# Gate/up weights of four experts loaded ahead of their down weights in a streamed mixture-of-experts kernel

### What is the reference?

```python
def moe_ffn(x, ...):                       # 256 tokens, D = 1024
    scores = sigmoid(xt @ router_w)        # 64 experts, the best 8 per token
    ...
    def step(acc, blk):
        tok, wt, e = blk
        xs = xt[tok]
        hdn = silu(xs @ w_gate[e]) * (xs @ w_up[e])      # two 1024 x 256 weights
        y = (hdn @ w_down[e]).astype(float32) * wt[:, None]   # 256 x 1024
        return acc.at[tok].add(y), None
```

### What does the change do?

In groups 8, 11, 12, 24 and 25 the gate/up parts of all four experts are issued first, then their four down parts. The six pairs of experts of these groups that came whole (numbers 18, 24, 26, 28, 52 and 54 and the one after each) come in parts. Group 25 no longer runs by pairs: it waits for the gate/up weights of all four and runs the four together. The counts that TensorE waits for (`DOWNS`) follow from `WHOLE`.

```diff
-WHOLE = frozenset((16, 18, 22, 24, 26, 28) + tuple(range(34, 56, 2)))
+WHOLE = frozenset((16, 22, 34, 36, 38, 40, 42, 44, 46, 48, 50))
 DOWNS = down_counts()
 GATE_UP = ("gu", "gu_rest")
+GATE_UPS_FIRST = (8, 11, 12, 24, 25)
...
                 for q in range(fourth + 2, TAIL, 2):
+                    if IN_GROUP[q] in GATE_UPS_FIRST:
+                        if q > STARTS[IN_GROUP[q]]:
+                            continue
+                        weights, others = weights_of(q), weights_of(q + 2)
+                        gate_ups(q, weights)
+                        gate_ups(q + 2, others)
+                        down_parts(q, weights)
+                        down_parts(q + 2, others)
+                        continue
                     weights = weights_of(q)
                     if q in WHOLE:
...
-                                 rest_at=KC // 4 if g == IN_GROUP[RESIDENT] else KC // 2, by_pairs=g == GROUPS - 1)
+                                 rest_at=KC // 4 if g == IN_GROUP[RESIDENT] else KC // 2)
```

### Where does the old version spend its time?

The page is one execution under the profiler, slowest core; times in us unless marked ns, Lnnn a source line. Parts: engine busy times, 40 slices in busy tenths (PEclk is TensorE's granted clock), DMA queues, the critical chain, the costliest instruction groups (busy, mean ns, idle before and its releaser), DMA issues.

```text
span 1213.0 us, 15268 instructions
## 1 busy us (share of the span) xinstructions
PE 1175.4 (97%) x5904; PEld 598.5 (49%) x5904; DVE 513.5 (42%) x1186; ACT 259.5 (21%) x470; POOL 1.0 (0%) x11
## 2 busy tenths in 40 slices
PE   9999999989899999999999999999798999999998
PEld 7866444434354444444645564444253444444344
DVE  4797423212222222226888783323122222222247
ACT  1513111111111111112412322111011111112122
POOL 0000000000000000000000000000000000000000
PEclk9999999989899999999999999999898999999999
DMA  9977999999999999999735588999999999999991
GB/s 379 412 302 293 388 411 430 426 422 420 423 427 430 430 430 428 420 421 420 303 139 207 217 346 322 404 425 428 427 432 413 428 428 428 431 432 418 421 407 36
DMA packets 44809, 461.11 MB, mean 380 GB/s; under 512 B 6977, under 2 KB 7490, under 8 KB 10178
## 3 DMA queue, kind: packets, MB, share of 16 engines
q1 hardware_dynamic: 41616, 456.61, 90.3%
q10 hardware_dynamic: 3122, 3.52, 0.8%
HBM read 459.07 MB, written 1.05 MB: 379 GB/s over the span
## 4 chain that ended last, share of the span: by engine, by line
PE 87%; DMA 9%; DVE 2%; issue 1%; SPq 0%; ACT 0%; ACTq 0%; DVEq 0%
PE ps L617 84%; DMA weights<-in_experts 9%; PE ps L725 1%; PE ps L872 1%; PE ps L879 1%; DMA xT<-in_xt 0%; DVE x_lo L1737 0%; PE ps L1167 0%; DVE x_res L1943 0%; DVE x_res L1640 0%; DVE z L1942 0%; DVE sorting L1718 0%; DVE scratch L1632 0%; DVE z L1632 0%; DVE z L1651 0%
## 5 line engine op out<-in xcount | busy, mean ns | idle before, releaser
L617 PE MATMUL ps<-weights,xT 128*64 128x512 f32 (+2 forms) x1944 | 479.4, 609 | 7.9 <-issue 5.4
L617 PE MATMUL ps<-weights,scratch 128*64 128x512 f32 (+3 forms) x1168 | 309.7, 584 | 0.9 <-DVE scratch L1819 0.8
L617 PEld LDWEIGHTS ps<-weights,xT 128*64 128x64 f32 (+2 forms) x1944 | 157.2, 136 | 220.8 <-issue 212.3
L617 PEld LDWEIGHTS ps<-weights,scratch 128*64 128x64 f32 (+2 forms) x1168 | 110.1, 143 | 128.3 <-issue 125.5
L617 PE MATMUL ps<-scratch,xT 128*64 128x512 f32 (+1 forms) x320 | 152.0, 630 | 19.8 <-DMA weights<-in_experts 10.4
L1814 DVE TENSOR_TENSOR scratch<-scratch,ps 128x256 f32<-128x256 f32 x56 | 23.6, 421 | 328.4 <-ACT scratch L1228 328.4
L1831 DVE SCALAR_TENSOR_TENSOR y_lo<-ps,slot_weight,y_hi 128x512 fp32r<-128x512 f32 x112 | 84.1, 751 | 153.1 <-ACT y_hi L1228 153.1
L1228 ACT ACTIVATE y_hi<-ps,slot_weight 128x512 fp32r<-128x512 f32 x112 | 77.0, 687 | 267.9 <-PE ps L617 267.9
L1228 ACT ACTIVATE scratch<-ps 128x256 f32<-128x256 f32 (+2 forms) x74 | 29.9, 404 | 447.4 <-PE ps L617 430.5
L1228 ACT ACTIVATE xT<-ps 128x512 f32<-128x512 f32 x132 | 77.4, 597 | 78.1 <-PE ps L617 59.1
L617 PE MATMUL ps<-onehot,x_hi 128*128 128x256 f32 x448 | 93.7, 294 | 0.0
(11 more groups left out here) (212 smaller groups left out, 792.9 us busy)
## 6 DMA issues: line engine op xcount, KB each, us to landing
weights<-in_experts SPq DMA_DIRECT2D x54, 3072.0 KB, 22.2
weights<-in_experts SPq DMA_DIRECT2D x114, 1024.0 KB, 12.3
weights<-in_experts SPq DMA_DIRECT2D x22, 2048.0 KB, 13.9
scratch<-in_experts SPq DMA_DIRECT2D x14, 3072.0 KB, 16.8
scratch<-in_experts SPq DMA_DIRECT2D x14, 1024.0 KB, 10.4
weights<-in_pgate SPq DMA_DIRECT2D x8, 1024.0 KB, 25.8
weights<-in_wkv SPq DMA_DIRECT2D x8, 1024.0 KB, 26.0
weights<-in_win SPq DMA_DIRECT2D x7, 1024.0 KB, 19.6
```

The lines of the kernel that those rows point to most:

```text
L617: return nc.tensor.matmul(out, lhsT, rhs, start=first, stop=last, skip_group_check=shared_bank)
```

### How long did it take before?

| | |
|---|---|
| time, median of 3 runs | 1214.84 us (1213.79 to 1216.08) |
| the profiled execution's own time | 1214.67 us |
| its span in the profile | 1213.0 us |
| TensorE matmul busy | 1175.4 us (97%) |
| TensorE idle until a load of expert weights landed | 12.9 us in 5 waits, longest 5.1 |
| TensorE idle with no releaser recorded ("issue") | 14.8 us in 4 waits, longest 4.9 |
| DMA moved | 461.11 MB, mean 380 GB/s |
| whole experts: issue to landing, median | 22.2 us |

### What was expected?

The prediction took the weight stream to bound the kernel where the change acts. About -1.5 us from group 25 run together and +1.6 us from parts summed to no change: 1215.0 us, range 1208.5 to 1220.5.

### Faster or slower?

Run time went up by 0.82%.

The changed kernel took 1225.19 us as the median of four runs (1224.54 to 1226.33), the kernel before beside it 1215.46 us. The ratio is 1.0082, with a 95% interval of 1.0069 to 1.0094: 9.7 us slower. The profiled execution has a span of 1222.8 us, where before it was 1213.0.

The account below looks back on a forecast made before the run.

Parts of the forecast that it names:

- The weight stream bounds the kernel: From group 8 to the end of layer 1's experts, DMA engines always busy (share 1.00 to 1.01) at 421 to 429 GB/s.
- The change moves bytes in a full queue: Where the change acts, it only reorders loads in a queue that stays full, and removes no bytes.
- Waits at the groups of four shrink and come back later: Groups 8 and 12 wait less (2.56 us, products 8.77 against 7.07 us); TensorE waits later, at group 25.
- TensorE would wait for the stream at group 25: TensorE runs ahead of a stream that ends no sooner, so it waits at group 25; last gate/up lands at 1128.
- Running group 25's four experts together gains up to 1.5 us a layer: Group 25: pairs ended at 1136.6, four together at 1135.1; layer 0 keeps perhaps 1 us, layer 1 0.55 us.
- The term that was set against the cost of the parts: The gain from running group 25's four experts together, about -1.5 us in the sum.
- Smaller transfers cost about 0.8 us a layer: Twelve experts a layer in parts at 421 not 429 GB/s cost 1.7 us a layer; half counted, 0.8 us.
- The way to slower that was named: TensorE idles 5 us or more ahead of group 25; low clock 1.7 us, parts 1.7 us: 3.4 us a layer, 1221.6 us.

### Why was the prediction wrong?

The forecast was no change, 1215.0 us, with 1220.5 as the upper end of the range; the kernel took 1225.19 us. The main cause: in group 12 the new order put two downs that could go at once behind two gate/ups that had to wait for group 11. The loads are issued by one engine in program order, so the downs waited 23 us (issued at 299 instead of 276 us), the DMA engines ran out of work and fell to 78 GB/s for four microseconds, and group 13 came 5.0 us later in layer 0 and 6.2 us later in layer 1 to its end, counted from group 10. TensorE was busy without a break in the pairs of experts behind it, and 10.0 of these 11.2 us still stood behind the last experts. With the order of group 12 alone put back the kernel took 1217.53 us instead of 1225.19; with that one group changed alone it took 1224.00, against 1215.89 before.

**The weight stream bounds the kernel: right in the main.** From group 8 on, the long stretches of the kernel before showed the DMA engines busy all the time at 421 to 429 GB/s, and the changed kernel still streams at 429 through the pairs. The Trainium skill (HBM Reference, Specifications (TRN2)) gives about 425 GB/s for a core that streams alone; the trace agrees with its 429. Under such a bound a hole in the stream is lost time: in layer 0 some 4.6 us of data were missing against the kernel with group 12's order put back, and the trace is 5.0 us later behind the hole. Not all of the loss is the late data itself. Counted from the down products of group 10, group 13's gate/up products began 3.3 us later in layer 0 and 3.5 us later in layer 1. Behind that wait they took 8.82 and 9.77 us instead of 7.09, with the granted clock at 0.58 in the stretch from 332 us and at 0.50 in that from 952 us, where the kernel before had 1.00 for them. The 1.7 and 2.7 us of slower products make up the 5.0 and 6.2 us.

**"The change moves bytes in a full queue": the step that failed.** That the queue stays full was read from the kernel before, as if it were a property of the stretch. It was a property of the issue order, which the change rewrites. The margin was thin already: in stretches of four microseconds the kernel before fell to 348 GB/s at 300 to 304 us and to 346 at 912 to 916, which the 421 GB/s of a stretch of 50 us hides. With 6.3 MB given by 277 us the engines just lasted until the next loads at 298; at 428 GB/s that is 14.7 us of work, on top of what was queued. With 4.2 MB it is 9.8 us, and the 4.9 us that are missing are the hole. The ring of slots says the same without a trace: experts 28 and 29 take slots freed by group 9, experts 30 and 31 slots freed by group 11. In groups 8 and 11 the slots come from one group or from two neighbours. In groups 24 and 25 they come from three (20 to 22, 22 to 24), but no hole shows there: with the order of group 12 alone put back, no stretch of four microseconds from 452 to 544 us fell under 410 GB/s. That kernel, with these four groups in the new order and all twelve experts in parts, took 1217.53 us.

**Waits at the groups of four shrink and come back later: right, but in the next group and not at group 25.** Group 8's wait for gate/up (2.56 us in layer 1) and its low clock went away, its products took 7.07 us instead of 8.77, and the next group then waited 9.51 us instead of 4.83. Group 12's wait shrank from 4.87 to 2.69 us in layer 0 and from 4.50 to 3.59 in layer 1, and group 13, which had not waited before, then waited 6.20 and 4.58 us. In layer 0 the shared expert of group 10 came at 287.57 us against 287.62: nothing gained up to there.

**TensorE would wait for the stream at group 25: right in kind, and not at the products that were named.** I expected the wait ahead of the gate/up products. In the changed kernel these began without one, since TensorE came late itself (by 5.0 us at group 14 of layer 0), and the wait stood ahead of the down products, 5.30 us in layer 0 and 4.34 in layer 1. With the order of group 12 put back, the waits at group 25 of layer 0 were 1.71 and 1.34 us ahead of the two halves of its gate/up products and 3.69 ahead of its down products.

**Running group 25's four experts together gains up to 1.5 us a layer: not seen.** The sum counted about 1.5 us for both layers, because the last gate/up weights land ahead of two downs. The gate/up products did end earlier: in layer 0, with the order of group 12 put back, at 519.37 us instead of 522.82. But the down products, which had followed without a wait, now waited 3.69 us and took 5.34 us instead of 3.64, and ended at 530.96 us instead of 528.92. No releaser is recorded for that wait, but the issue times point to the same holding back in small: group 25's first two downs were issued at 487 to 495 us in the kernel before, and from 504 us on in the new order, behind the last gate/up halves. No run put group 25 back by itself. Over the whole kernel, with the new order in groups 8, 11, 24 and 25 the time was 1217.53 us; with the same twelve experts in parts and no new order it was 1217.10. The term that was set against the cost of the parts was worth nothing that can be seen.

**Smaller transfers cost about 0.8 us a layer: right in size, and the reason is not borne out.** The twelve experts a layer in parts, and nothing else changed, took the kernel to 1.0011 times the time (1.0002 to 1.0021), about 1.2 us for both layers. The reason given was a stream at 421 and not 429 GB/s. Where groups 24 and 25 are loaded, at 1090 to 1165 us, that kernel streamed at 422 GB/s, the kernel before at 420. Where the 1.2 us go isn't shown.

**The way to slower that was named isn't what happened.** It gave 1221.6 us by idling at group 25, the low clock and slower parts. With groups 24 and 25 put back as they were, the kernel still took 1222.69 us, most of the loss. How much they add by themselves stays open: the medians say 2.5 us and the profiled spans 1.6 us while group 12 keeps its new order, but the whole change without group 12's order is only 1.6 us above the kernel before, of which the parts have 1.2.

### What carries over to other kernels?

A queue that is always full in the profile is full under the order in which its loads are issued, and a mean over 50 us (421 GB/s here) hides four microseconds at 346. Before reordering, write down for each load which event frees its buffer, and look for a load with a late event put ahead of loads that are ready. Here 23 us of holding back two transfers of 1 MB each cost about 5 us a layer. Where one engine issues all loads in program order, this case speaks for sorting them by when their buffers come free first and by when their data is needed second; other kernels were not measured.

### What did the runs show of the hardware that was not expected?

TensorE's idle time told little of the kernel's time. With the order of group 12 put back it waited 24.7 us for expert weights and 17.0 us with no releaser recorded, 14.0 us more than the 27.7 us of the kernel before, and the kernel was only 1.6 us slower by the medians and 2.5 in the profiled spans; its busy time was 1164.0 us instead of 1175.4. The idle time had partly replaced products that ran by pairs or at the low clock: group 25's gate/up products of layer 0 took 3.64 us twice, where by pairs in the kernel before they had taken 8.79 and 3.63 us, and group 8's of layer 1 took 7.07 instead of 8.77.

The clock followed the idle time. After the wait of 6.20 us for group 13 in the changed kernel, the granted clock was 0.58 in the four microseconds from 332 us on, between the two levels that other stretches show, 0.50 and 1.00 (1.2 and 2.4 GHz), and back at 1.00 in the next four; the gate/up products took 8.82 us, where the kernel before, without that wait, took 7.09.

```profile
331.86 8.82 PE L627 MATMUL ps<-weights,xT 128*64 128x512 f32 x32 [6.20 <-DMA weights<-in_experts]
```

```profile
332.00:336.00 4.00, 4.00 (x12) 1.18 (x14) 0.00 (x0) 0.00 (x0) 0.00 (x0) 0.58 1.04 438
336.00:340.00 4.00, 4.00 (x20) 1.26 (x18) 0.00 (x0) 0.00 (x0) 0.00 (x0) 1.00 1.10 473
```

The first of these is a line of TensorE's timeline: start, length, the instructions and the idle time before them. The others are stretches: start:end, length, busy time of each engine, granted clock, DMA share, GB/s.
